# Another order of the products in the opening of a feed-forward stage, and of the last joins

### What does this kernel compute?

```python
for l in range(DEPTH):
    ...
    mix_out = jnp.einsum("btd,de->bte", merged, w_out[l])
    x = x + rms_norm(mix_out, norm_mix_post[l])
    h = rms_norm(x, norm_ffn_pre[l])
    gate = causal_dwconv(jnp.einsum("btd,df->btf", h, ffn_w_gate[l]), ffn_conv_w[l], ffn_conv_b[l])
    up = jnp.einsum("btd,df->btf", h, ffn_w_up[l])
    ffn_out = jnp.einsum("btf,fd->btd", jax.nn.gelu(gate, approximate=True) * up, ffn_w_down[l])
    x = x + rms_norm(ffn_out, norm_ffn_post[l])
```

### What does the change do?

In the opening the products G1 and G2 of pair 1 run right behind G1 and G2 of pair 0. Their weights come by two transfers of their own (early_rows, 512 KB each) and their low parts have their own places. The remaining operands are turned in the order G5, G3, G6, G7, G4 (before: G3, G7, G5, G6, G4), one operand's turns beside each product. VectorE scales the left halves of rows 2 and 3 first, and each difference follows as soon as its rows are there. The weight sums S1, S2 and S4 of pair 1 are taken within the opening, and the loads of pair 1's quarters stand in another order. In the ending, the four low parts of the last weights stand ahead of the joins of tiles 0 and 1 in VectorE's list, and the joins of tile 3 ahead of the sums of tile 2.

```diff
-OPENING = [(0, q) for q in (G1, G2, G3, G7, G5, G6, G4)]
+OPENING = [(0, G1), (0, G2), (1, G1), (1, G2)] + [(0, q) for q in (G5, G3, G6, G7, G4)]
 HALF_TIME = [(2, G1), (2, G5), (2, G6), (2, G2), (2, G7), (2, G3), (0, D7), (2, G4), (1, D7),
              (3, G1), (3, G5), (3, G6), (3, G2), (3, G7), (3, G3), (0, D1), (3, G4), (1, D1)]
-FIRST = OPENING + [(1, q) for q in (G1, G2, G5, G6, G7, G3, G4)] + HALF_TIME
+FIRST = OPENING + [(1, q) for q in (G5, G6, G7, G3, G4)] + HALF_TIME
...
-CELLS_OPENING = {(0, A11): 1, (0, A12): 3, (0, A21): 9, (0, A22): 4, (0, LO1): 2, (0, LO2): 11, (0, S1): 7, (0, S2): 6, (0, S4): 0}
+CELLS_OPENING = {(0, A11): 1, (0, A12): 3, (0, A21): 9, (0, A22): 4, (0, LO1): 2, (0, LO2): 7, (0, S1): 11, (0, S2): 6, (0, S4): 0}
-SUMS_AT_FIRST = {6: ((1, S1),), 7: ((1, S2),), 8: ((1, S4), (1, S3))}
+SUMS_AT_FIRST = {9: ((1, S3),)}
-TURNS = (G1, G1, G2, G2, G3, G3, G7, G7, G5, G5, G6, G6, G4, G4)
-TURN_BANKS = (0, 6, 4, 0, 2, 0, 2, 0, 2, 0, 0, 2, 0, 2)
-TURN_AFTER = (None, None, None, 0, None, 3, 4, 5, 6, 7, 9, 8, 10, 11)
-OPENING_BANKS = (4, 6, 7, 5, 3, 4, 4)
+TURNS = (G1, G1, G2, G2, G5, G5, G3, G3, G6, G6, G7, G7, G4, G4)
+TURN_BANKS = (0, 6, 4, 0, 2, 0, 2, 0, 2, 0, 2, 0, 2, 0)
+TURN_AFTER = (None, None, None, 0, None, 3, 4, 5, 6, 7, 8, 9, 10, 11)
+OPENING_BANKS = (4, 6, 5, 7, 6, 6, 4, 4, 4)
...
-        rows_t3 = ar(0, 2 * D2_).rearrange("p (n d) -> p n d", n=2)
-        rows_t1 = ar(32, 2 * D2_).rearrange("p (n d) -> p n d", n=2)
+        rows_t3 = ar(32, 2 * D2_).rearrange("p (n d) -> p n d", n=2)
+        rows_t1 = [ar(82.25, D2_), ar(88.5, D2_)]
...
+        early_rows, early_lo = ({q: t[:, 12288 + Q * k:12288 + Q * (k + 1)] for k, q in enumerate((G1, G2))} for t in (h_rows, hl_flat))
...
+        def early(i, x, q):
+            return isinstance(i, int) and (i, x) == (0, 1) and q in (G1, G2)
...
             store_x1(2)
+            sp.wait_ge(unit_done, ALL_OUT)
+            for k, q in enumerate((G1, G2)):
+                sp.dma_start(early_rows[q].rearrange("p (j n) -> p j n", j=HALF), w_up_d[:, HALF * k:HALF * (k + 1), 0:P])\
+                    .then_inc(read_back[3], 16)
             store_x1(3)
...
                 else:
                     after_op(i, 0, G1)
                     load_quad(i, 1, A11)
-                    after_sum(i, 0, S3)
-                    load_quad(i, 1, A21)
+                    after_op(i, 0, G5)
+                    load_quad(i, 1, A12)
                     sp.wait_ge(op_lo_ready, done(i, 0, G2))
                     after_sum(i, 0, S4)
                     load_quad(i, 1, A22)
-                    after_op(i, 0, G2)
-                    load_quad(i, 1, A12)
-                after_op(i, 1, G2)
+                    after_sum(i, 0, S3)
+                    load_quad(i, 1, A21)
+                if later:
+                    after_op(i, 1, G2)
+                else:
+                    after_op(i, 0, G6)
                 load_quad(i, 2, A21)
...
             need(3)
-            first_product(0, (3,))
+            first_product(0, between((less_hi, 3)))
             need(4)
             first_product(1)
-            for r in range(4, 6):
-                turn_pieces(r)
-                less_hi(r)
+            first_product(2)
+            turn_pieces(4)
+            first_product(3, between((less_hi, 4)))
+            turn_pieces(5)
+            less_hi(5)
             turn_pieces(6)
-            turn_pieces(7)
             need(6)
-            first_product(2, (6, 7))
-            turn_pieces(8)
+            product(0, 0, G5, 4, between((less_hi, 6), (turn_pieces, 7)))
+            less_hi(7)
+            need(8)
+            product(0, 0, G3, 5, between((turn_pieces, 8)))
+            less_hi(8)
             turn_pieces(9)
-            need(8)
-            first_product(3, (8, 9))
-            turn_pieces(10)
+            less_hi(9)
             need(10)
-            first_product(4, (10,))
+            product(0, 0, G6, 6, between((turn_pieces, 10)))
+            less_hi(10)
             turn_pieces(11)
-            turn_pieces(12)
             less_hi(11)
+            need(12)
+            product(0, 0, G7, 7, between((turn_pieces, 12)))
             less_hi(12)
-            need(12)
-            pe.wait_ge(product_copied, copied(0, 0, G1))
-            first_product(5)
             turn_pieces(13)
             less_hi(13)
             need(14)
-            pe.wait_ge(product_copied, copied(0, 0, G6))
-            first_product(6)
+            product(0, 0, G4, 8)
             ff_step(0, len(OPENING))
...
+                if early(i, x, q):
+                    act.wait_ge(read_back[3], 32)
+                elif q in (G1, G2, G4, D1, D2, D3):
                     act.wait_ge(*landed(i, source))
                 else:
                     act.wait_ge(weights_summed, summed(i, sum_of(x, q)))
-                act.copy(hi_cells[hi_slot(i, pos)], cell_rows[cell_of(i, source)]).then_inc(op_hi_ready, 1)
+                rows = early_rows[q] if early(i, x, q) else cell_rows[cell_of(i, source)]
+                act.copy(hi_cells[hi_slot(i, pos)], rows).then_inc(op_hi_ready, 1)
 
             def keep_product(i, p, q, bank):
 
...
             pieces_rest(3)
             x1_square(3)
+            hi(0, 2)
             keep_product(0, 0, G1, 4)
-            for r in range(4, 6):
-                pieces_hi(r)
-                if r == 5:
-                    hi(0, 2)
+            hi(0, 3)
+            pieces_hi(4)
+            hi(0, 4)
+            for r in range(4, 7):
                 pieces_rest(r)
-            pieces_hi(6)
-            pieces_hi(7)
-            hi(0, 3)
-            pieces_rest(6)
+                pieces_hi(r + 1)
+            keep_product(0, 0, G5, 6)
+            hi(0, 5)
             pieces_rest(7)
             pieces_hi(8)
+            pieces_rest(8)
             pieces_hi(9)
-            hi(0, 4)
-            pieces_rest(8)
+            hi(0, 6)
             pieces_rest(9)
             pieces_hi(10)
-            hi(0, 5)
-            keep_product(0, 0, G5, 3)
             pieces_rest(10)
             pieces_hi(11)
+            keep_product(0, 0, G6, 4)
+            hi(0, 7)
+            pieces_rest(11)
             pieces_hi(12)
-            pieces_rest(11)
             pieces_rest(12)
-            hi(0, 6)
             pieces_hi(13)
+            hi(0, 8)
             pieces_rest(13)
-            hi(0, 7)
-            keep_product(0, 0, G6, 4)
-            act.wait_ge(halves_added, folded(0, 0, G2))
-            act.copy(ff_x[:, X1, :], ps[:, 5, :]).then_inc(product_copied, 1)
-            hi(0, 8)
+            hi(0, 9)
+            hi(0, 10)
+            first_tap(0, 0, 0)
+            keep_product(0, 0, G4, 4)
+            keep_product(0, 1, G1, 5)
...
             x1_rows(2)
+            weight_sum(0, (0, S1))
             mix_ms(3)
             lo(0, 0)
             x1_rows(3)
             x1_ms(2)
             lo(0, 1)
+
+            def t1_rows(n):
+                dve.wait_ge(xn_left, 2 + n + 1)
+                dve.wait_ge(sq_done, 1 + 2 * TT)
+                dve.tensor_tensor(rows_t1[n], x_rows[:, 2 + n, LEFT], x_rows[:, n, LEFT], ALU.subtract).then_inc(h_summed, 1)
+
+            def t2_rows(n):
+                dve.wait_ge(xn_ready, 2 + TT + 2 + n + 1)
+                dve.wait_ge(h_summed, T_OPS + 1 + n)
+                dve.wait_ge(turned2, 4)
+                dve.tensor_tensor(x_rows[:, n, LEFT], x_rows[:, 2 + n, RIGHT], rows_t1[n], ALU.subtract).then_inc(h_summed, 1)
+
+            def t3_rows(n):
+                dve.wait_ge(xn_ready, 2 + TT + 4)
+                dve.tensor_tensor(rows_t3[:, n, :], x_rows[:, 2 + n, RIGHT], x_rows[:, 2 + n, LEFT], ALU.subtract).then_inc(h_summed, 1)
+
+            def t4_rows(n):
+                dve.wait_ge(h_summed, T_OPS + 3 + n)
+                dve.tensor_tensor(x_rows[:, n, RIGHT], x_rows[:, n, RIGHT], x_rows[:, n, LEFT], ALU.subtract).then_inc(h_summed, 1)
+
+            x1_scale_half(2, LEFT, xn_left)
+            x1_ms(3)
+            lo(0, 2)
+            t1_rows(0)
+            x1_scale_half(3, LEFT, xn_left)
+            t1_rows(1)
+            lo(0, 3)
+            plus_product(0, 0, G2)
             x1_scale_half(2, RIGHT, xn_ready)
-            x1_ms(3)
-            x1_scale_half(2, LEFT, xn_left)
+            weight_sum(0, (0, S2))
+            lo(0, 4)
             x1_scale_half(3, RIGHT, xn_ready)
-            weight_sum(0, (0, S1))
-            x1_scale_half(3, LEFT, xn_left)
-            weight_sum(0, (0, S2))
             weight_sum(0, (0, S4))
-            lo(0, 2)
-            dve.wait_ge(xn_ready, 2 + TT + 4)
-            dve.wait_ge(xn_left, 2 + 2)
-            dve.wait_ge(tile_stored[0], tiles_stored(0) + 16)
+            t2_rows(0)
+            lo(0, 5)
+            t2_rows(1)
+            fold_sum(0, 0, G2, IN_PARTS + 1)
+            weight_sum(0, (0, S3))
+            lo(0, 6)
             for n in range(2):
```

(165 more changed lines are left out.)

1 line of the change is left out of this document (removed).

### What does the profiler show before the change?

The page is one execution under the profiler, slowest core; times in us unless marked ns, Lnnn a source line. Parts: engine busy times, 40 slices in busy tenths (PEclk is TensorE's granted clock), DMA queues, the critical chain, the costliest instruction groups (busy, mean ns, idle before and its releaser), DMA issues.

```text
span 2702.6 us, 39695 instructions
## 1 busy us (share of the span) xinstructions
PE 2652.7 (98%) x14131; PEld 2262.6 (84%) x14131; DVE 2126.3 (79%) x2430; ACT 1433.8 (53%) x1814; POOL 308.1 (11%) x387
## 2 busy tenths in 40 slices
PE   8999999999999999999979999999999999999997
PEld 6888888888888888888868888888888888888886
DVE  7788888888666554433678898998989989898988
ACT  4365555555643332223555656656666665656663
POOL 1000000000011010000000112212121221212110
PEclk9999999999999999999999999999999999999999
DMA  5344444445534334445635679889897988879785
GB/s 183 116 144 128 144 128 140 132 133 160 202 102 132 90 133 140 140 140 181 208 94 165 205 187 204 174 219 197 195 203 189 204 180 212 196 183 215 181 203 186
DMA packets 473020, 450.62 MB, mean 167 GB/s; under 512 B 15314, under 2 KB 359510, under 8 KB 470632
## 3 DMA queue, kind: packets, MB, share of 16 engines
q1 hardware_dynamic: 417240, 329.30, 39.5%
q0 software_dynamic: 45328, 101.38, 20.6%
q10 hardware_dynamic: 10368, 18.88, 1.8%
HBM read 346.73 MB, written 102.76 MB: 166 GB/s over the span
## 4 chain that ended last, share of the span: by engine, by line
PE 45%; DVE 2%; issue 1%; ACT 1%; DMA 1%; SPq 0%; DVEq 0%; POOL 0%; ACTq 0%; POOLq 0%
PE ps L1322 20%; PE ps L1326 10%; PE ps L1390 5%; PE ps L1389 5%; PE ps L1388 5%; DVE h_rows L3042 0%; DMA h_rows<-down_products 0%; DVE cells L2831 0%; PE ps L1276 0%; DVE cell_parts L2841 0%; DMA down_products<-arena 0%; DVE h_rows L3087 0%; DVE h_rows L3092 0%; DVE arena L2845 0%; ACT cell_parts L1863 0%
## 5 line engine op out<-in xcount | busy, mean ns | idle before, releaser
L1863 ACT CAST cell_parts<-cells 128x1024 fp32r<-128x1024 f32 x325 | 341.9, 1052 | 311.4 <-PE ps L1390 129.5
L2841 DVE TENSOR_TENSOR cell_parts<-cells,cell_parts 128x1024 fp32r<-128x1024 f32 x314 | 383.4, 1221 | 78.8 <-ACT cell_parts L1863 78.8
L1322 PE MATMUL ps<-hl,cell_parts 128*128 128x512 f32 x1408 | 352.4, 392 | 2.8 <-ACT hl L1847 1.6
L2198 POOL DMA_DIRECT2D down_products<-arena x252 | 216.6, 977 | 839.1 <-ACT arena L1914 814.8
L1322 PEld LDWEIGHTS ps<-hl,cell_parts 128*128 128x128 f32 x1408 | 259.6, 189 | 54.1 <-ACT hl L1847 1.8
L2232 DVE TENSOR_TENSOR w_lo<-raw,w_hi 128x2048 fp32r<-128x2048 f32 x68 | 155.7, 2290 | 150.0 <-ACT w_hi L1494 145.8
L1322 PE MATMUL ps<-h_t,cell_parts 128*128 128x512 f32 x1056 | 265.3, 393 | 3.9 <-issue 2.6
L1322 PEld LDWEIGHTS ps<-h_t,cell_parts 128*128 128x128 f32 x1056 | 194.9, 189 | 43.0 <-issue 3.0
L1390 PE MATMUL ps<-cell_parts,act_rows_parts 128*128 128x512 f32 x560 | 221.1, 395 | 0.0
L1388 PE MATMUL ps<-cell_parts,act_parts 128*128 128x512 f32 x560 | 220.9, 394 | 0.0
L1494 ACT CAST w_hi<-raw 128x2048 fp32r<-128x2048 f32 x69 | 131.6, 1908 | 150.4 <-PE ps L943 106.7
(11 more groups left out here) (373 smaller groups left out, 5513.1 us busy)
## 6 DMA issues: line engine op xcount, KB each, us to landing
down_products<-arena POOLq DMA_DIRECT2D x280, 256.0 KB, 5.6
quads<-in_w_in SPq DMA_DIRECT2D x116, 512.0 KB, 4.2
cells<-in_ffn_w_down SPq DMA_DIRECT2D x80, 512.0 KB, 6.4
cells<-in_ffn_w_gate SPq DMA_DIRECT2D x77, 512.0 KB, 6.5
cells<-in_ffn_w_up SPq DMA_DIRECT2D x66, 512.0 KB, 6.5
arena<-in_ffn_w_down SPq DMA_DIRECT2D x64, 512.0 KB, 5.7
raw<-in_w_in SPq DMA_DIRECT2D x30, 1024.0 KB, 6.0
raw<-in_w_out SPq DMA_DIRECT2D x24, 1024.0 KB, 5.0
```

Source lines behind the costliest of these rows:

```text
L1322: return pe.matmul(ps[:, bank, :], part_hi[:, j, :], h[:, j, :, :].rearrange("p r t -> p (r t)"), start=opens, stop=(j == HALF - 1), skip_ ...
L1863: act.copy(hi_cells[hi_slot(i, pos)], cell_rows[cell_of(i, source)]).then_inc(op_hi_ready, 1)
L2198: pool.dma_start(dst, src, accum_op=ALU.add).then_inc(acc_added[s], 16)
L2841: dve.tensor_tensor(cell_lo[cell_of(i, source if apart is None else apart)], cell_rows[cell_of(i, source)], f32(hi_cells[hi_slot(i, pos)]) ...
```

### How fast was the old version?

| what | value |
|---|---|
| time, median of 3 | 2705.32 us (2704.44 to 2706.18) |
| the profiled execution: its time, its span | 2704.22 us, 2702.6 us |
| TensorE busy (PE) | 2652.7 us, 98% of the span |
| VectorE busy (DVE) | 2126.3 us, 79% |
| ScalarE busy (ACT) | 1433.8 us, 53% |
| 1350 to 1370 us: PE, DVE, ACT busy, granted clock | 11.48, 17.35, 10.60 us; 0.83 |
| 1370 to 1390 us: the same | 18.09, 9.65, 15.64 us; 1.00 |
| 1390 to 1410 us: the same | 16.32, 14.59, 10.81 us; 0.91 |
| 1410 to 1430 us: the same | 15.06, 12.74, 7.68 us; 0.91 |
| 2640 to 2702 us: the same | 46.16, 50.08, 22.26 us; 0.90 |
| TensorE's waits of 0.1 to 1.2 us between 1353.8 and 1396 us, summed | 5.2 us |

### What did the forecast say?

In the feed-forward opening TensorE was taken to be bound by waits, not its own products. Opening 15.7 - 5.5 - 2, about 8 us, plus 1.5 us in the ending: 2705.3 - 9.5, about 2696 us, range 2690 to 2702.

### What happened to the run time?

About level: a run takes 0.14% more time than it did.

The changed kernel takes 2709.12 us (median of 20 runs, 2705.70 to 2712.53) against 2705.28 us for the kernel before (20 runs, 2703.22 to 2707.06): the ratio is 1.0014, 95% interval 1.0009 to 1.002. It is slower by 3.8 us.

The account below looks back on a forecast made before the run.

Parts of the forecast that it names:

- The hole of 5.41 us: Feed-forward opening: TensorE's 5.41 us wait for VectorE's first row differences would go, filled by two ready products of pair 1.
- The 2.58 us ahead of the last product: Feed-forward opening: TensorE's 2.58 us wait ahead of the last two half products would go.
- New short waits of 5.5 us: Opening: turning one operand beside each product gives 10 to 11 us of short waits against about 5, giving back 5.5 us.
- The low clock's 3.2 us: Opening: sixteen transposes and eight wide matmuls at the lower clock after the first two waits cost about 3.2 us, to go.
- 4.49 us ahead of pair 1's G7: Opening: of TensorE's 4.49 us wait for ScalarE's copy of a second-pair product, about 2 us would stay.
- The ending was to gain 1.5 us: Ending: with low parts first, VectorE fills its 2.5 us idle time before the joins; counted as 1.5 us gained.
- The prediction's own way to slower: Opening: late early weight load, 4 us waits at five operands, some 6 us of clock: about 2711 us; chance of slower 0.05.

### Why was the prediction wrong?

The prediction was 2696 us, 9.5 us faster: 8 us from the opening of the feed-forward part and 1.5 us from the ending. The kernel became 3.8 us slower.

**The main cause of the loss.** Two operations stand late in VectorE's list of the opening: the addition of pair 0's product G7, and the weight sum S3 of pair 1. With both moved ahead and all else of the change kept, the kernel took 2703.18 us instead of 2709.12; with the addition alone 2706.18, with the sum alone 2706.03. The change put G7 into the bank that pair 0's last product, G4, adds into, so that the addition must read the bank first, and it put the addition behind two weight sums and two low parts; TensorE waited 5.70 us there. The late sum held up ScalarE's list, and by it the copy that pair 1's G7 needs: 4.26 us of wait, 1.83 with the sum alone moved ahead. The 5.9 us that both moves give back are more than the whole loss.

**Why the gain did not come even so.** With both moved ahead the opening took 97.12 us, against 96.94 before and some 89 forecast. Split into TensorE's waits and the time in which it does not wait:

| opening, us | waits | rest | sum |
|---|---|---|---|
| before | 21.1 | 75.8 | 96.9 |
| changed | 23.1 | 78.7 | 101.8 |
| changed, both operations ahead | 18.0 | 79.1 | 97.1 |
| forecast, against before | -5.0 | -3.2 | -8.2 |

With the two operations moved ahead, the waits fall by 3.1 of the 5.0 us forecast. The rest was to fall by 3.2 us with the clock and rose by 3.3, so most of the missing 8 us stands there. Four wide products of 3.5 to 3.7 us ran at the lower clock level in that run (0.51 to 0.55 granted); at 1.00 one took 2.1. Counted over all rows of the opening, the lower level cost 7.4 us there against 5.2 before; some 1 us of the 3.3 stays without a name.

Step by step:

- The hole of 5.41 us was to go, and it did: the two early products ran where TensorE had stood, and the transposes behind them ran at the full clock (1.04 us for eight, granted clock 1.00). Their weights came in time: the two loads of 512 KB landed in 5.8 and 6.9 us, and no wait for them shows.
- The 2.58 us ahead of the last product, and the low clock behind them, were to go too. This is the step that failed first. The wait became 5.70 us where the forecast had none, and the product still took 3.75 us. The forecast had read the products' order on TensorE, but not which instruction must read the last product's bank first, nor where that instruction stood in VectorE's list.
- New short waits of 5.5 us were allowed for. From the opening's first transposes to the last product of pair 0, without the long waits, TensorE waited 11.4 us instead of 6.8, 4.5 us more; with the 1.1 us that the last product waited once the addition was moved ahead it is 5.7. This term was right.
- The low clock's 3.2 us were to be saved. This is the second step that failed. Three wide products of 3.5 to 3.8 us stand in the changed opening; before, there were one of 3.65 us and sixteen transposes. All rows at the lower level together took 7.1 us more than rows of the same size at the full clock; before, it was 5.2. Two of the three wide products follow nothing longer than waits of 1.6 us (granted clock 0.53 and 0.55), and the forecast had no loss of clock for the short waits; no run took them away, so whether they cause it stays open.
- Of the 4.49 us ahead of pair 1's G7, 2 were to stay; 4.26 us stayed. Before, four products of pair 1 ran between the end of pair 0 and that G7 (11.3 us) and covered VectorE's and ScalarE's work; two of them were what was moved to the front. With the weight sum alone moved ahead the wait was 1.83 us, the size forecast.
- The ending was to gain 1.5 us. VectorE's part fell by 2.9 us, but the last stores took 2.6 us longer. With the low parts alone ahead in the old kernel it gained 2.6 us (2702.98 against 2705.53); with the joins of tile 3 moved as well, 0.7 us (2704.83 against 2705.55), which is not clear of noise. The forecast did not look at the stores.

The prediction's own way to slower named 2711 us, near the 2709.12 measured, but that is luck: it wanted a late weight load and waits of 4 us at each of five operands, and neither came.

The rival reason, that the new order of turning with its short waits makes the kernel slower, was tested by turning both halves of an operand within the product ahead: 2707.43 us, 1.7 us less, since the waits moved to the next copy and to the late addition (7.07 us). It is not the main cause of the loss: with that order kept and the two operations moved ahead, the kernel is no slower than before. It also stays open why the changed kernel's runs spread over 6.8 us, and those of before over 3.8.

### What carries over to other kernels?

Work that is moved into a hole leaves a hole where it came from: list what it covered there, and on which engine that work waits. When a product gets another bank, find the instruction that frees that bank and its place in the other engine's list; here three short operations out of place were worth 5.9 us. Count short waits as time, and read the granted clock among them too: four wide products behind waits of 1.1 to 1.6 us ran at 0.51 to 0.55 here, with the two operations moved ahead. At the end of a kernel, count to the landing of the last store: here VectorE's part became 2.9 us shorter, but the span ended 6.05 us behind it instead of 3.45.

### What did the runs show of the hardware?

TensorE's granted clock fell without a long wait. In the changed kernel it was 1.00 over the wide product at 1372.86 us (2.12 us) and 0.53 over the one at 1381.57 us (3.60 us); ahead of this second one TensorE had waited 1.61, 0.15, 1.14 and 1.13 us between runs of work. From 1375 to 1410 us the granted clock was 0.79. What made it fall was not shown.

The same work behind the same waits ran at either level. The wide product behind the wait of 1.61 us took 2.12 us in the changed kernel (at 1372.86 us, granted clock 1.00) and 3.68 us with the two late operations moved ahead (at 1372.32 us, granted clock 0.51), though the order of work is the same up to there. Whether this is what spreads the times of the changed kernel was not tried.

Three stores of 1 MB that add to rows already in memory landed in 7.8 us (median) where they started 2.5 and 9.4 us apart (kernel before, and again with the low parts alone moved), and in 10.8 us where they started 2.5 and 5.7 us apart (changed kernel; 10.5 with the ending alone); the small last stores beside them then took 4.8 to 5.3 us instead of 2.8 to 3.0.
